# Side tasks of the attention stage in another order, and row scaling of the probabilities on ScalarE

### What is the reference?

```python
fq, fk, nq = rms_norm(...)                       # 8 heads each, width 128
p = masked_softmax(fq @ fk.T * scale + c_i - c_k)   # forgetting attention, 8 heads
o_fox = p @ fv
# native sparse attention, 8 heads in 2 key groups, three branches
xb = windows(kc or vc) + pe ; k_cmp, v_cmp = silu(xb @ w1) @ w2
p_cmp = masked_softmax(nq @ k_cmp.T) ; o_cmp = p_cmp @ v_cmp
q_r, k_slc, k_win = rope(...)
o_slc = softmax(q_r @ k_slc.T) @ v_slc ; o_win = softmax(q_r @ k_win.T) @ v_win
o_nsa = g0 * o_cmp + g1 * o_slc + g2 * o_win     # gates: sigmoid, one per row, head and branch
x = x + gate1 * (concat(o_fox, o_nsa) @ w_out)
x = x + gate2 * (relu(h(x) @ w_up) ** 2 @ w_down)
```

### What was edited?

The row scaling of the probabilities goes from VectorE to ScalarE, after the copy of the item before it. VectorE forms the factor: the reciprocal of the row sum, and for sparse items its product with the gate in a new 128x2 tile. The sparse items run over four heads of one branch and then four of the other, instead of the branches in turn. Compression units come two to an item over items 1 to 8, instead of two or three over items 1 to 6. GpSimd rotates the second half of the queries last. The side tasks get another order and other places, and the buffers are handed to the ring in the order keys, values, queries, raw keys.

```diff
             active = (*active, *ACT_SLOTS)
         if i == GROW:
             last.update({k: i - 1000 for k in KCV_SLOTS})
-            for rank, slots_of in enumerate((Q_SLOTS, FK_SLOTS, FV_SLOTS, KRAW_SLOTS)):
+            for rank, slots_of in enumerate((FK_SLOTS, FV_SLOTS, Q_SLOTS, KRAW_SLOTS)):
                 last.update({k: i - 1 + 0.1 * rank + 0.01 * (k - slots_of[0]) + 0.05 for k in slots_of})
         k = min(active, key=lambda k: (last.get(k, -1), k))
         before.append(max((j for j in range(i) if slots[j] == k), default=None))
...
         kn, kst = sb("cmp_keys", [64, 2, HD]), sb("cmp_stats", [64, 4])
         p, pT = sb("probs", [P, 3, T]), sb("probsT", [P, 2, T])
         nmax, rsum, rinv = sb("neg_max", [P, 3]), sb("row_sum", [P, 3]), sb("row_inv", [P, 2, 2])
+        weight = sb("row_weight", [P, 2])
         aux = sb("fox_aux", [ND, FOX, P], BF16)
         pcw = sb("cmp_probs", [P, NSA * 64 + 64])
         pc = pcw[:, 0:NSA * 64].rearrange("p (h n) -> p h n", h=NSA)
...
         pt_done, pt_ready, pv_done, cmp_pv = sem("pT_done"), sem("pT_ready"), sem("pv_done"), sem("cmp_pv_done")
         aux_ready, turned, turned_read, cs_read = sem("fox_aux_ready"), sem("turned"), sem("turned_read"), sem("cmp_scores_read")
         c_v, c_e, c_pad = sem("cmp_vector"), sem("cmp_exp"), sem("cmp_pad")
-        o_hi, o_lo = sem("o_hi"), sem("o_lo")
+        o_hi, o_lo, gated = sem("o_hi"), sem("o_lo"), sem("row_weight")
 
         ITEMS = FOX + 2 * NSA
 
-        TASKS = [("fq", 0), ("fq", 1), ("nq", 0), ("nq", 1), ("rotated", 0), ("rotated", 1), ("keys", 0), ("hidden", 0),
-                 ("keys", 2), ("layer2", 0), ("hidden", 1), ("layer2", 1), ("cmp_keys", 0), ("cmp_scores", 0), ("keys", 1),
+        TASKS = [("fq", 0), ("fq", 1), ("nq", 0), ("nq", 1), ("rotated", 0), ("keys", 0), ("hidden", 0), ("layer2", 0),
+                 ("keys", 2), ("hidden", 1), ("cmp_keys", 0), ("layer2", 1), ("cmp_scores", 0), ("rotated", 1), ("keys", 1),
                  ("keys", 3), ("cmp_probs", 0), ("cmp_probs", 1)]
         TASK = {task: i for i, task in enumerate(TASKS)}
-        AT = {0: (2, 3), 3: (4,), 4: (5,), 5: (6,), 6: (7,), 7: (8, 9), 9: (10,), 10: (11,), 11: (12,), 12: (13,), 13: (14, 15),
-              17: (16,), 18: (17,)}
+        AT = {0: (2, 3), 3: (4,), 4: (5,), 6: (6,), 8: (7, 8), 10: (9,), 11: (10,), 12: (11, 12), 13: (13,), 14: (14,), 15: (15,),
+              18: (16,), 19: (17,)}
         CS = TASK["cmp_scores", 0]
-        UNITS_AT = {1: (0, 1, 2), 2: (3, 4, 5), 3: (6, 7), 4: (8, 9, 10), 5: (11, 12, 13), 6: (14, 15)}
+        UNITS_AT = {i: (2 * i - 2, 2 * i - 1) for i in range(1, 9)}
         SCALE_AT = range(10, 10 + POOL_EARLY - POOL_FIRST)
         CMP_AT = {20: 0, 22: 1}
         OUT_AT = {6: 0, 10: 1, 20: 2, 26: 3}
...
                 eng.wait_ge(turned_read, t + 1 if t < CS else t)
 
         def head_of(i):
-            return (i, None) if i < FOX else ((i - FOX) // 2, (i - FOX) % 2)
+            return (i, None) if i < FOX else (4 * ((i - FOX) // 8) + i % 4, (i - FOX) // 4 % 2)
 
         def four_of(i):
             return i // 4 if i < FOX else 2 + (i - FOX) // 8
...
                     m = slice(2 * half, 2 * half + 2)
                     rope(t + half, s.kraw[:, br, m], cos[:, m].unsqueeze(2), sin[:, m].unsqueeze(2), (2, NG))
 
-            def rope_queries(half):
+            def rope_queries(t, half):
                 nq = s.qraw[:, half * 512:(half + 1) * 512].rearrange("p (o h d) -> p o h d", o=1, h=4)
-                rope(half, nq, cos[:, 0:1, :].unsqueeze(1), sin[:, 0:1, :].unsqueeze(1), (1, 4))
+                rope(t, nq, cos[:, 0:1, :].unsqueeze(1), sin[:, 0:1, :].unsqueeze(1), (1, 4))
 
             pool.wait_ge(xl, 2)
             windows(nc.gpsimd, 0, 1, xb_set)
             pool.wait_ge(tabs_in, 16)
             pool.wait_ge(turned, TASK["nq", 1] + 1)
-            rope_queries(0)
+            rope_queries(0, 0)
             pool.wait_ge(xl, 4)
             windows(nc.gpsimd, 1, 0, xb_set)
-            rope_queries(1)
-            rope_keys(2, 0)
+            rope_keys(1, 0)
             pool.wait_ge(xl, 6)
             windows(nc.gpsimd, 1, 1, xb_set)
-            rope_keys(4, 1)
+            rope_keys(3, 1)
+            rope_queries(5, 1)
             accumulate_late(nc, pool, s, POOL_FIRST, POOL_EARLY)
 
         @block.tensor
...
                 kind, i = TASKS[t]
                 if kind in ("fq", "nq", "rotated"):
                     if kind == "rotated":
-                        pe.wait_ge(roped, i + 1)
+                        pe.wait_ge(roped, 5 * i + 1)
                     for h in range(4):
                         c = (FOX * HD if kind == "fq" else 0) + (4 * i + h) * HD
                         mm = nc.tensor.transpose(bank[:, h * P:(h + 1) * P], s.qraw[:, c:c + HD], s.ident)
...
                         mm = nc.tensor.transpose(bank[:, h * P:(h + 1) * P], pcw[:, c:c + P], s.ident)
                 else:
                     br, g = divmod(i, NG)
-                    pe.wait_ge(roped, 4 + 2 * br)
+                    pe.wait_ge(roped, 3 + 2 * br)
                     for m in range(TM):
                         mm = nc.tensor.transpose(bank[:, m * P:(m + 1) * P], s.kraw[:, br, m, g, :], s.ident)
                 mm.then_inc(turned, 1)
...
                     act.wait_ge(pt_done, i - 2)
                 nc.scalar.activation(p[:, i % 3, :], s.gb[i % 2][:, :], ACT.Exp, bias=nmax[:, i % 3:i % 3 + 1],
                                      accum_out=rsum[:, i % 3:i % 3 + 1]).then_inc(p_ready, 1)
+
+            def normalise(i):
+                if i < FOX:
+                    act.wait_ge(r_ready, 2 * i + 2)
+                    factor = rinv[:, 1, i % 2:i % 2 + 1]
+                else:
+                    act.wait_ge(gated, i - FOX + 1)
+                    factor = weight[:, i % 2:i % 2 + 1]
+                nc.scalar.activation(p[:, i % 3, :], p[:, i % 3, :], ACT.Copy, scale=factor).then_inc(pn_ready, 1)
 
             def copy(i):
                 act.wait_ge(pt_done, i + 1)
...
                     exp(i)
                 if 2 <= i <= ITEMS + 1:
                     copy(i - 2)
+                if 1 <= i <= ITEMS:
+                    normalise(i - 1)
                 for t in AT.get(i, ()):
                     read(t)
                 if i in OUT_AT:
...
                 if i == 0:
                     windows_hi(0, 2)
                     windows_hi(0, 3)
-                if i in (3, 4):
-                    windows_hi(1, 2 * (i - 3))
-                    windows_hi(1, 2 * (i - 3) + 1)
-                if i == 3:
+                if i in (3, 5):
+                    windows_hi(1, i - 3)
+                    windows_hi(1, i - 2)
+                if i == 5:
                     hidden(0)
-                if i == 8:
+                if i == 9:
                     act.wait_ge(k2v, 1)
                     nc.scalar.activation(kst[:, 2:3], kst[:, 1:2], ACT.Sqrt).then_inc(k2s, 1)
-                if i == 7:
+                if i == 9:
                     hidden(1)
-                if i == 13:
+                if i == 14:
                     act.wait_ge(c_v, 4)
                     nc.scalar.activation(pc, pc, ACT.Exp).then_inc(c_e, 1)
                 for u in splits_at(i):
...
                 dve.wait_ge(s_done, i + 1)
                 nc.vector.tensor_reduce(nmax[:, i % 3:i % 3 + 1], s.gb[i % 2][:, :], AX.X, ALU.max, negate=True).then_inc(max_ready, 1)
 
-            def normalise(i):
+            def row_factor(i):
 
                 dve.wait_ge(p_ready, i + 1)
+                if i >= 2:
+                    dve.wait_ge(pn_ready, i - 1)
                 nc.vector.tensor_scalar(rinv[:, 0, i % 2:i % 2 + 1], rsum[:, i % 3:i % 3 + 1], 1e-30, None, ALU.max).then_inc(r_ready, 1)
                 dve.wait_ge(r_ready, 2 * i + 1)
                 nc.vector.reciprocal(rinv[:, 1, i % 2:i % 2 + 1], rinv[:, 0, i % 2:i % 2 + 1]).then_inc(r_ready, 1)
-                dve.wait_ge(r_ready, 2 * i + 2)
                 h, br = head_of(i)
-                part, r = p[:, i % 3, :], rinv[:, 1, i % 2:i % 2 + 1]
-                if br is None:
-                    nc.vector.tensor_scalar(part, part, r, None, ALU.mult).then_inc(pn_ready, 1)
-                else:
+                if br is not None:
                     c = FOX + 3 * h + 1 + br
-                    nc.vector.tensor_scalar(part, part, r, s.gates[:, c:c + 1], ALU.mult, ALU.mult).then_inc(pn_ready, 1)
+                    dve.wait_ge(r_ready, 2 * i + 2)
+                    if i >= FOX + 2:
+                        dve.wait_ge(pn_ready, i - 1)
+                    nc.vector.tensor_tensor(weight[:, i % 2:i % 2 + 1], rinv[:, 1, i % 2:i % 2 + 1], s.gates[:, c:c + 1],
+                                            ALU.mult).then_inc(gated, 1)
 
             def table(at, g):
                 return tabs[:, at - B_COS + g * 64:at - B_COS + (g + 1) * 64].unsqueeze(1).broadcast_to([P, 4, 64])
...
                 if i < ITEMS:
```

(22 more changed lines are left out.)

### What did one profiled run look like?

How to read it: one execution, slowest core, us unless ns; L and a number is a source line. 1 busy time by engine, 2 the same in 40 slices (tenths; PEclk the granted TensorE clock), 3 DMA queues, 4 the chain that set the end, 5 groups by cost and what they waited for, 6 DMA issues and landing times. The chain is left out here.

```text
span 945.9 us, 10603 instructions; the slowest of 8 cores (935.8 to 945.9 us)
## 1 busy us (share of the span) xinstructions
PE 869.6 (92%) x3724; PEld 672.9 (71%) x3724; DVE 785.7 (83%) x1052; ACT 513.3 (54%) x755; POOL 120.5 (13%) x79
## 2 busy tenths in 40 slices
PE   6898999999999999999686878899999999999997
PEld 3676788888778777778455656666677777777775
DVE  6978888788879887897788586888888888888887
ACT  5234332144433333443645666667777777777774
POOL 0000000000000000000594155210111111110000
PEclk9787788899999999999998899999999999999999
DMA  8989999999799999999356385897899999999994
GB/s 274 342 240 334 305 313 285 301 337 318 251 306 299 341 322 340 328 307 330 111 159 225 149 265 164 276 328 241 277 330 333 337 331 337 323 345 323 340 325 150
DMA packets 75174, 272.96 MB, mean 289 GB/s; under 512 B 8390, under 2 KB 9033, under 8 KB 74608
## 3 DMA queue, kind: packets, MB, share of 16 engines
q1 hardware_dynamic: 75024, 272.15, 87.7%
q0 software_dynamic: 96, 0.12, 0.0%
HBM read 271.59 MB, written 0.52 MB: 288 GB/s over the span
## 5 line engine op out<-in xcount | busy, mean ns | idle before, releaser
L333 ACT ACTIVATE w_hi<-w_raw 128x1024 fp32r<-128x1024 f32 x175 | 184.0, 1059 | 216.5 <-DMA w_raw<-in_weights 154.4
L339 DVE TENSOR_TENSOR w_lo<-w_raw,w_hi 128x1024 fp32r<-128x1024 f32 x175 | 225.2, 1299 | 75.1 <-ACT w_hi L333 72.5
L339 DVE TENSOR_TENSOR w_lo<-keys_values,w_hi 128x1024 fp32r<-128x1024 f32 x150 | 191.6, 1293 | 28.0 <-ACT w_hi L333 23.9
L333 ACT ACTIVATE w_hi<-keys_values 128x1024 fp32r<-128x1024 f32 x150 | 158.8, 1061 | 49.0 <-PE product_bank L431 48.9
L429 PE MATMUL product_bank<-w_hi,act_hi 128*128 128x512 f32 x384 | 161.1, 420 | 18.7 <-DVE w_lo L339 11.0
L349 DVE CUSTOM_DVE_ANT_0 w_raw<-w_raw,c_spread 128x1024 f32<-128x1024 f32 x145 | 172.4, 1218 | 4.2 <-DMA w_raw<-in_ada 4.1
L430 PE MATMUL product_bank<-w_lo,act_hi 128*128 128x512 f32 x384 | 159.0, 414 | 0.0
L431 PE MATMUL product_bank<-w_hi,act_lo 128*128 128x512 f32 x384 | 158.3, 412 | 0.0
L429 PE MATMUL product_bank<-w_hi,o_hi 128*128 128x512 f32 x320 | 134.1, 419 | 10.5 <-DVE w_lo L339 5.3
L431 PE MATMUL product_bank<-w_hi,o_lo 128*128 128x512 f32 x320 | 125.5, 392 | 0.0
L430 PE MATMUL product_bank<-w_lo,o_hi 128*128 128x512 f32 x320 | 125.3, 392 | 0.0
(11 more groups left out here) (253 smaller groups left out, 1155.6 us busy)
## 6 DMA issues: line engine op xcount, KB each, us to landing
w_raw<-in_weights SPq DMA_DIRECT2D x175, 512.0 KB, 7.3
keys_values<-in_weights SPq DMA_DIRECT2D x150, 512.0 KB, 9.3
w_raw<-in_ada SPq DMA_DIRECT2D x149, 512.0 KB, 6.9
keys_values<-in_ada SPq DMA_DIRECT2D x12, 512.0 KB, 6.7
front_work<-in_ada SPq DMA_DIRECT2D x9, 512.0 KB, 7.4
keys_values<-in_x SPq DMA_DIRECT2D x3, 1024.0 KB, 10.1
act_slots<-in_ada SPq DMA_DIRECT2D x6, 512.0 KB, 19.6
front_work<-in_x SPq DMA_DIRECT2D x1, 1024.0 KB, 15.8
```

The lines of the kernel that those rows point to most:

```text
L333: nc.scalar.activation(s.w_hi[:, n % HL], s.slots[SLOT[i]], ACT.Copy).then_inc(s.w_hi_ready, 1)
L339: nc.vector.tensor_tensor(s.w_lo[:, n % HL], s.slots[SLOT[i]], s.w_hi[:, n % HL].bitcast(F32), ALU.subtract).then_inc(s.w_lo_ready, 1)
```

### What were the times without the change?

| what | value |
|---|---|
| time, median of 3 runs | 947.99 us (945.06 to 949.13) |
| the profiled execution | 947.68 us, its span 945.9 us |
| cores | 935.8 to 945.9 us |
| TensorE busy | 869.6 us (92%) |
| VectorE busy | 785.7 us (83%) |
| ScalarE busy | 513.3 us (54%) |
| GpSimd busy | 120.5 us (13%) |
| DMA queue 1 | 272.15 MB, 87.7% of 16 engines' span |

### Faster or slower?

Change in run time: +0.76%.

The changed kernel takes 953.75 us (median of 11 runs, 952.36 to 969.61) against 947.99 us (11 runs, 945.06 to 970.65), so it is 5.8 us slower by the medians. With the slowest run of each left out as disturbed, the ratio is 1.0076 (95% interval 1.0057 to 1.0096), or about 7 us, which still takes in two runs of the changed kernel at 961 us, with a granted clock of 0.91 to 0.92 on four of the eight cores.

What follows compares the result with a forecast made beforehand. The prediction took VectorE to bound the attention stage's first part, with TensorE busy 42.7 of 50 us in the second. Its terms, -5 - 6 + 3 = -8 us, led from 948 to 940 us, 8 in 10 within 931 to 950.

Steps and rivals of the forecast that it cites:

- VectorE was said to bound the first part: Attention stage before item 10: eight row scalings (5.2 us) leaving VectorE, spread units and an earlier last window gain 5 us.
- The 16 later scalings on ScalarE: Row scalings of about 0.63 us each, fourteen in items 10 to 23, lose 3 us in the chain through ScalarE.
- TensorE's wait of 7.8 us ahead of the second compression layer: Attention stage: silu stands behind splits, the product one item later; new places leave two items, gaining 6 us.
- A shift of the stage: After the attention stage: the ring is full at 660 to 700 us, so later stages shift earlier as a whole.
- The later handover of the query buffers: Attention stage: costs nothing, as the ring is filled again by item 16.
- The strongest way to the other side: ScalarE paces items 10 to 23 (+9 us), early gains shrink to 3 us: about 954 us; slower by over 0.5%: 0.13.

### Why was the prediction wrong?

The forecast was 940 us, 8 us faster, within 931 to 950; measured were 953.75 us, 5.8 us slower by the medians and 0.76% by the ratio. The main cause is the row scaling on ScalarE, ahead of ScalarE's roundings of the weights. With that part alone put into the old kernel it took 955.26 us where the kernel before took 949.66 us (ratio 1.0061), and the attention stage grew from 129.4 to 135.8 us. With the rest of the change alone it took 946.70 us (ratio 0.9969) and the stage was 128.5 us; the scaling on top of that made it 136.8 us.

- VectorE was said to bound the first part, so that taking off 5.2 us of row scalings and spreading the compression units would gain 5 us. This is the step that failed. VectorE was busy 46.3 of 58 us, but in a loop with ScalarE: its scaling stood in the time in which it waited for ScalarE's rounding. With the scaling left out altogether, items 0 to 5 took 44.0 us against 44.4. Moved to ScalarE it stood between the exponential and that rounding and made the first ten items 4.3 us longer in the old order of the side tasks and 3.7 us in the new. With the same scaling behind ScalarE's side tasks and roundings, in the old order, the first ten items came back to 72.8 us (72.4 before).
- The 16 later scalings on ScalarE were to lose 3 us in items 10 to 23. In the old order those items came out level (-0.2 us); beside the new side tasks they were 2.1 us longer (54.7 against 52.6), 1.4 us on the cores with an undisturbed clock. The forecast put nothing in for what leaves VectorE there, yet with no scaling on any engine these items were 6.0 us shorter, so in the old order one price was paid in place of the other. What was not counted either is the exit: the last scaling queued behind a side task and a copy, and the output projection began 2.4 us later after the last item in the old order and 2.5 us later in the new. That this place in the queue causes it is read from the timeline; no run moved the last scaling alone. The forecast priced ScalarE by busy time in one stretch, and most of the loss came in two others.
- TensorE's wait of 7.8 us ahead of the second compression layer was to go, worth 6 us. The wait went, from 7.5 us to nothing on core 0, but waits of 7.6 and 6.6 us for ScalarE's copies of the hidden sums came in its place. The side tasks, the order of the sparse items and that of the buffers together made the first ten items 3.8 us shorter and items 10 to 23 3.0 us longer, 0.9 us of the stage in all; the total gained 0.31% (0.16 to 0.47). Having the two copies one item earlier in the changed kernel removed their waits, but it still took 954.74 us (ratio to before 1.0065), as TensorE then waited for scaled rows.
- A shift of the stage was to reach the end. This held, for a loss: from the first output product on, the kernels took 357.0 and 357.2 us.
- The later handover of the query buffers was to cost nothing. It was not tried by itself; the kernel with everything but the scaling, which contains it, is not slower.
- The strongest way to the other side was put at 954 us, by ScalarE pacing items 10 to 23 for 9 us. That the time is the measured one is luck: those items gave none of it in the old order and 2.1 us in the new.

### What carries over to other kernels?

When two engines take turns, the busy share of the fuller one does not show that its work is on the path: look at what it does in the gap in which it waits for the other, since moving work out of that gap frees nothing, and lengthens the other's turn if it is put ahead of what the first one waits for. Here both sizes were seen: 0.4 us gained over five items by leaving the work out, 4.3 us lost over ten by moving it. Before moving an operation to an engine with spare time, write down what it will stand ahead of in that in-order queue, and who waits for that; an operation without a hurry belongs behind the one that another engine waits for. A wait that is removed is a gain only when the next reason to wait lies further off.

### What did the runs show of the hardware?

A product of two 128x1 columns on VectorE, with a median of 0.16 us over the 16 of core 0, took up to 1.89 us. The timeline of the changed kernel, core 0:

```profile
542.65 2.35 POOL L371 TENSOR_TENSOR keys_values<-keys_values,w_raw 128x1024 f32<-128x1024 f32 x1 [1.60 <-ACT w_raw L358]
...
542.92 0.16 DVE L1380 RECIPROCAL row_inv<-row_inv 128x1 f32<-128x1 f32 x1
...
543.12 1.89 DVE L1387 TENSOR_TENSOR row_weight<-row_inv,gates 128x1 f32<-128x1 f32 x1
```

It ends at 545.01 us, as GpSimd's addition ends at 545.00 us, while the reciprocal, with one input, was not held up. The full row scaling of the kernel before was held up too, at up to 2.20 us against 0.55: from 529.15 to 531.35 us, under a GpSimd addition from 528.72 to 531.08 us. Moving the large operation away thus did not take VectorE wholly out of GpSimd's way; ScalarE waited 2.8 us in all for these factors. The Trainium skill, page "SBUF — State Buffer", section "SBUF: two separate sides", says that VectorE and GpSimd share a port pair that is taken for a whole instruction, on VectorE's side by operations in a two-port mode, or with two SBUF inputs when the GpSimd operation reads SBUF, as this addition does. By that page the factor with two inputs is exposed and the reciprocal is not, and the trace agrees: 1.89 us beside 0.16 us under the same GpSimd instruction.
